# Token means issued ahead of products, and a last residual split between accumulating DMAs and VectorE

## The diff under test

It acts in four places. In the first stage the mean of tile t+1 is issued ahead of tile t's products, squares and their additions are moved between other work, x is loaded in quarters with a wait for the quarter of the buffer alone, and the stores of hT are moved out, into the second and third head of attention. The first operand of the gate units is loaded in the fifth head instead of at the end of the eighth, and its four combinations are computed by VectorE in the last steps of attention, not behind them. At the end of attention the load of seven heads' results is issued earlier, and the load of the pooled results behind the last attention store. At the end of the kernel the residual of chunks 0, 2, 4, 6, 8, 10 is added by accumulating DMAs from memory, that of the other ten by VectorE; GpSimd adds none, and ten residual chunks instead of sixteen are loaded ahead. Left out of the diff are the semaphores' declarations.

```diff
...
@@ -427,13 +426,19 @@
 
 
         nv = 0
-        for t in range(6):
+
+        def token_mean(t):
             for m in range(4):
                 p.wait_ge(dve_done, ("square add", t, 3))
                 if t >= 1:
                     p.wait_ge(act_done, ("root", t - 1))
                 ins = e.matmul(bank(7)[:, 0:TN], lhsT=mean, rhs=acc4[:, m, :], start=(m == 0), stop=(m == 3))
             ins.then_inc(pe_done, T.mark(pe_done, ("mean", t)))
+
+        token_mean(0)
+        for t in range(6):
+            if 1 <= t < 5:
+                token_mean(t + 1)
             if t == 0:
                 p.wait_ge(got_wv[0], 0)
             p.wait_ge(dve_done, ("h", t))
@@ -443,6 +448,8 @@
                 for k in range(16):
                     value_one(0, b, k, 2 + nv % 3, ("V", 0, b))
                 nv += 1
+            if t == 0:
+                token_mean(1)
             for k in range(16):
                 proj_one(0, t, k, t)
         p.wait_ge(got_wf, 0)
@@ -789,9 +796,9 @@
                                    scale=cvec[:, C_PSC + oc:C_PSC + oc + 1])
             ins.then_inc(act_done, T.mark(act_done, ("F", n)))
 
-        def squares(t):
-            for m in range(4):
-                p.wait_ge(*((got_x[t % 2], t) if t else (got_x0[m], 0)))
+        def squares(t, ms):
+            for m in ms:
+                p.wait_ge(got_x[t % 2][m], t)
                 if m == 0:
                     if t:
                         p.wait_ge(pe_done, ("mean", t - 1))
@@ -805,23 +812,33 @@
                 e.activation(out=dst[:], in_=xt[t % 2][:, 4 * m:4 * m + 4, :], func=AF.Square).then_inc(
                     act_done, T.mark(act_done, ("square", t, m)))
 
-        squares(0)
-        p.wait_ge(dve_done, "bqs")
-        for t in range(6):
+        def root(t):
             p.wait_ge(pe_done, ("mean", t))
             if t >= 2:
                 p.wait_ge(dve_done, ("h", t - 2))
             e.activation(out=rs0[t % 2][:], in_=bank(7)[:, 0:TN], func=AF.Sqrt,
                          bias=cvec[:, C_EPS:C_EPS + 1]).then_inc(act_done, T.mark(act_done, ("root", t)))
-            if t < 5:
-                squares(t + 1)
-            for b in vblocks[t]:
+
+        squares(0, range(4))
+        p.wait_ge(dve_done, "bqs")
+        root(0)
+        squares(1, range(4))
+        for t in range(6):
+            for n, b in enumerate(vblocks[t]):
                 kn = BLK[b][1]
                 p.wait_ge(pe_done, ("V", 0, b))
                 e.activation(out=V[0:kn, b, 0:4, 0:128],
                              in_=bank(2 + b % 3)[0:kn, 0:512].rearrange("p (h d) -> p h d", h=4),
                              func=AF.Copy).then_inc(act_done, T.mark(act_done, ("V", 0, b)))
+                if 1 <= t < 4 and n < 2:
+                    squares(t + 2, (2 * n, 2 * n + 1))
+            if t == 0:
+                root(1)
             item(("proj", 0, t, 16))
+            if t == 0:
+                squares(2, range(4))
+            if t < 4:
+                root(t + 2)
         p.wait_ge(dve_done, ("f", 5))
         e.activation(out=ta[:], in_=tf[:], func=AF.Abs).then_inc(act_done, T.mark(act_done, "abs"))
         p.wait_ge(act_done, "abs")
@@ -1135,7 +1152,7 @@
             for s in range(NS):
                 for it in PLAN[h][1][s]:
                     if it[0] == "proj" and it[1] >= 16:
-                        due.append([h * NS + s + (2 if h == 7 else 4), (it[1] - 16, it[2])])
+                        due.append([h * NS + s + (2 if it[:3] == ("proj", 23, 5) else 4), (it[1] - 16, it[2])])
         for a, b in zip(due[-2::-1], due[:0:-1]):
             a[0] = min(a[0], b[0])
         out = {}
@@ -1152,13 +1169,17 @@
         e.tensor_scalar(out=bqs[:], in0=cvec[:, C_BQ:C_BQ + 8], scalar1=QSCALE, scalar2=None, op0=ALU.mult).then_inc(
             dve_done, T.mark(dve_done, "bqs"))
         e.tensor_copy(out=identb[:], in_=consts[:, K_ID:K_ID + 128]).then_inc(dve_done, T.mark(dve_done, "identb"))
-        for t in range(6):
+
+        def square_adds(t):
             for m in range(1, 4):
                 p.wait_ge(act_done, ("square", t, m))
                 if m > 1:
                     p.wait_ge(dve_done, ("square add", t, m - 1))
                 e.tensor_tensor(out=acc4[:], in0=acc4[:], in1=sq4[(m - 1) % 2][:], op=ALU.add).then_inc(
                     dve_done, T.mark(dve_done, ("square add", t, m)))
+
+        square_adds(0)
+        for t in range(6):
             p.wait_ge(act_done, ("root", t))
             e.reciprocal(out=rs0[t % 2][:], in_=rs0[t % 2][:]).then_inc(dve_done, T.mark(dve_done, ("rs", t)))
             p.wait_ge(dve_done, ("rs", t))
@@ -1166,7 +1187,12 @@
                 ins = e.scalar_tensor_tensor(out=hT[:, k, t * TN:(t + 1) * TN], in0=xt[t % 2][:, k, :],
                                              scalar=cvec[:, C_G1 + k:C_G1 + k + 1], in1=rs0[t % 2][:], op0=ALU.mult,
                                              op1=ALU.mult)
-            ins.then_inc(dve_done, T.mark(dve_done, ("h", t)))
+                if k % 4 == 3:
+                    ins.then_inc(dve_done, T.mark(dve_done, ("h", t) if k == 15 else ("h part", t, k // 4)))
+                if k == 7 and 1 <= t < 5:
+                    square_adds(t + 1)
+            if t == 0:
+                square_adds(1)
         for t in range(6):
             p.wait_ge(pe_done, ("f", t))
             p.wait_ge(act_done, ("square", 5, 3))
@@ -1285,17 +1311,22 @@
                     dve_done, T.mark(dve_done, ("bp", k, g, v)))
 
         late = []
+        pieces = [(5,), (3,), (4,), (6,)]
+        last_u = 7 * NS + [s for s in range(NS) if ("proj", 23, 5, 16) in PLAN[7][1][s]][0]
+        assert last_u + 5 < 8 * NS
         for i in range(8 * NS):
             logits(i)
+            if late and i >= late[0][0]:
+                normalize(*late.pop(0)[1:])
             for c, t in DPLAN.get(i, ()):
                 difference(c, t)
-            if late and i >= late[0][0]:
-                normalize(*late.pop(0)[1:])
+            if pieces and i > last_u:
+                first_pieces("G", 0, pieces.pop(0))
             if ATT[i % NS][9]:
                 late.append((i + 2, i // NS, ATT[i % NS][0]))
         for _, h, ti in late:
             normalize(h, ti)
-        first_pieces("G", 0, (5, 3, 4, 6))
+        assert not pieces
 
 
         def sums_of(i, which):
@@ -1558,7 +1589,7 @@
             if c == 0:
                 p.wait_ge(dve_done, ("rstd", "ff norm", 2, 1))
             out_stt(2, c)
-            if c % 3 == 2:
+            if c not in BY_DMA:
                 p.wait_ge(got_r1p, 0)
                 p.wait_ge(dve_done, ("out stt", 2, c))
                 e.tensor_tensor(out=mix[:, c, :], in0=mix[:, c, :], in1=r1p[c], op=ALU.add).then_inc(
@@ -1573,6 +1604,9 @@
                 NX["B", _p[0][1], _c] = len(NX)
         if _p is not None and _p[1][0] == "out":
             NX["C", _p[0][1], _p[1][1]] = len(NX)
+    BY_DMA = (0, 2, 4, 6, 8, 10)
+    for _c in BY_DMA:
+        NX["C", 2, _c] = len(NX)
 
     def gpsimd_program(e):
         p = Port(e, T)
@@ -1816,12 +1850,10 @@
                 g = step[1]
                 for oc in range(16):
                     load_slabP(g * 32 + 19 + oc)
-        p.wait_ge(got_r1p, 0)
-        for c in range(16):
-            if c % 3 != 2:
-                p.wait_ge(dve_done, ("out stt", 2, c))
-                e.tensor_tensor(out=mix[:, c, :], in0=mix[:, c, :], in1=r1p[c], op=ALU.add).then_inc(
-                    pool_done, T.mark(pool_done, ("out", 2, c)))
+        for c in BY_DMA:
+            p.wait_ge(dve_done, ("out stt", 2, c))
+            add_from(NX["C", 2, c], c, r1S[:, (2 * 16 + c) * TW:(2 * 16 + c + 1) * TW].rearrange(
+                "p (t n) -> p t n", t=2))
 
 
     def sync_program(e):
@@ -1834,28 +1866,26 @@
         load(got_consts, 0, consts[:], consts_d[:, :])
 
         def load_x(t):
-            if t == 0:
-                for m in range(4):
-                    load(got_x0[m], 0, xt[0][:, 4 * m:4 * m + 4, :].rearrange("p k n -> p (k n)"),
-                         x[:, 4 * m * TN:4 * (m + 1) * TN])
-                return
-            if t == 1:
-                p.wait_ge(act_done, ("square", 0, 3))
-            if t >= 2:
-                p.wait_ge(dve_done, ("h", t - 2))
-                p.wait_ge(act_done, ("square", t - 2, 3))
-            load(got_x[t % 2], t, xt[t % 2][:].rearrange("p k n -> p (k n)"), x[:, t * 16 * TN:(t + 1) * 16 * TN])
+            for m in range(4):
+                if t == 1:
+                    p.wait_ge(act_done, ("square", 0, 3))
+                if t >= 2:
+                    p.wait_ge(act_done, ("square", t - 2, m))
+                    p.wait_ge(dve_done, ("h part", t - 2, m) if m < 3 else ("h", t - 2))
+                load(got_x[t % 2][m], t, xt[t % 2][:, 4 * m:4 * m + 4, :].rearrange("p k n -> p (k n)"),
+                     x[:, (16 * t + 4 * m) * TN:(16 * t + 4 * m + 4) * TN])
 
         load_x(0)
         load_x(1)
```

(44 more changed lines are left out.)

## The program it belongs to

```python
def rmsnorm(x, g):
    xf = x.astype(jnp.float32)
    y = xf * lax.rsqrt(jnp.mean(xf * xf, axis=-1, keepdims=True) + EPS)
    return (y * g.astype(jnp.float32)).astype(x.dtype)
...
def reference(...):
    r = jnp.concatenate([meta, x], axis=1)          # 16 + 2048 tokens, 2048 wide
    h = rmsnorm(r, mix_pre_g)
    z = h @ w_in + b_in                             # q, k, v, forget logits, u, g_attn, g_pool
    A = forgetting_attention(q, k, v, log_sigmoid(f_logit))
    P = multiscale_pool(u, pool_w, pool_scale)
    m = sigmoid(g_attn) * (A @ w_attn_o) + sigmoid(g_pool) * (P @ w_pool_o)
    r = r + rmsnorm(m @ w_out, mix_post_g)
    ff = conv_ffn(rmsnorm(r, ffn_pre_g), w_ffn_up, conv_w, conv_b, w_ffn_down)
    r = r + rmsnorm(ff, ffn_post_g)
    return r[:, N_META:]
```

## Where the time went without the edit

| | us |
|---|---|
| median of 3 timed runs | 4152.19 (3829.99 to 4172.53) |
| the profiled execution | 3833.73 |
| its span on the slowest core | 3832.2 |
| spans of the eight cores | 3806.2 to 3832.2 |
| PE busy | 3289.1 (86%) |
| DVE busy | 2472.0 (65%) |
| ACT busy | 1403.1 (37%) |
| POOL busy | 922.0 (24%) |

### Its profile

How to read it: one execution, slowest core, us unless ns; L and a number is a source line. 1 busy time by engine, 2 the same in 40 slices (tenths; PEclk the granted TensorE clock), 3 DMA queues, 4 the chain that set the end, 5 groups by cost and what they waited for, 6 DMA issues and landing times.

```text
span 3832.2 us, 65395 instructions; the slowest of 8 cores (3806.2 to 3832.2 us)
## 1 busy us (share of the span) xinstructions
PE 3289.1 (86%) x21709; PEld 2098.1 (55%) x21709; DVE 2472.0 (65%) x4191; ACT 1403.1 (37%) x2389; POOL 922.0 (24%) x1559
## 2 busy tenths in 40 slices
PE   4688989875698989889977898979999988899984
PEld 2255555543465656556644565645566655566652
DVE  4455445534353565366289789788859687959677
ACT  2225555543122332332244343334435244425242
POOL 0010110222121342162143122233312124312115
PEclk7699999997899999999988999999999999999997
DMA  8733212213776997898789888978988878988873
GB/s 186 124 45 67 42 41 43 42 26 77 128 126 121 183 186 131 167 212 148 140 174 193 178 181 163 186 154 186 222 163 162 157 155 176 220 171 162 160 175 99
DMA packets 226427, 543.23 MB, mean 142 GB/s; under 512 B 24872, under 2 KB 75304, under 8 KB 224424
## 3 DMA queue, kind: packets, MB, share of 16 engines
q0 software_dynamic: 108096, 319.24, 51.0%
q1 hardware_dynamic: 118000, 219.81, 19.6%
HBM read 736.25 MB, written 93.72 MB: 217 GB/s over the span
## 4 chain that ended last, share of the span: by engine, by line
PE 59%; DVE 16%; DMA 11%; issue 8%; ACT 3%; POOL 2%; SPq 1%; DVEq 0%; POOLq 0%; ACTq 0%
PE ps L604 34%; PE ps L416 7%; PE ps L636 5%; PE ps L683 5%; PE ps L423 4%; DMA slabP<-w_out 2%; DMA sums<-sS 2%; DVE up L1362 2%; PE ps L549 2%; DMA src<-w_g 2%; DVE sums L1335 2%; PE ps L478 2%; DVE act L1414 1%; DMA mix<-r1S 1%; DMA src<-w_up 1%
## 5 line engine op out<-in xcount | busy, mean ns | idle before, releaser
L604 PE MATMUL ps<-raw,sums 128*128 128x344 bf16 x2880 | 493.6, 315 | 118.1 <-DVE up L1362 77.4
L875 ACT ACTIVATE cp<-ps 128x344 f32<-128x344 f32 x630 | 283.0, 455 | 828.0 <-PE ps L604 643.5
L604 PE MATMUL ps<-bp,src 128*128 128x344 bf16 x2880 | 482.1, 310 | 24.1 <-ACT cp L875 24.0
L604 PE MATMUL ps<-raw,src 128*128 128x344 bf16 x2880 | 486.8, 313 | 0.1
L416 PE MATMUL ps<-hT,slabA 128*128 128x344 bf16 x2304 | 410.5, 320 | 58.4 <-ACT qT L758 25.3
L604 PEld LDWEIGHTS ps<-raw,sums 128*128 128x128 bf16 x2880 | 281.7, 99 | 279.1 <-issue 139.3
L604 PEld LDWEIGHTS ps<-bp,src 128*128 128x128 bf16 x2880 | 281.1, 98 | 168.4 <-issue 30.7
L604 PEld LDWEIGHTS ps<-raw,src 128*128 128x128 bf16 x2880 | 285.3, 99 | 146.1 <-issue 1.4
L1239 DVE TENSOR_TENSOR T<-ps,cq 128x512 f32<-128x512 f32 (+4 forms) x360 | 216.2, 605 | 230.8 <-PE ps L478 187.3
L838 ACT ACTIVATE PT<-T,negc 128x512 bf16<-128x512 f32 (+4 forms) x360 | 234.4, 654 | 328.6 <-DVE T L1239 161.1
L604 PE MATMUL ps<-act,src 128*128 128x344 bf16 x2112 | 340.1, 313 | 16.8 <-ACT cp L875 10.6
(11 more groups left out here) (140 smaller groups left out, 4858.8 us busy)
## 6 DMA issues: line engine op xcount, KB each, us to landing
src<-w_up POOLq DMA_DIRECT2D x88, 512.0 KB, 6.8
src<-w_g POOLq DMA_DIRECT2D x48, 768.0 KB, 10.1
src<-w_up POOLq DMA_DIRECT2D x44, 768.0 KB, 8.6
src<-w_up POOLq DMA_DIRECT2D x132, 256.0 KB, 6.9
src<-sS SPq DMA_DIRECT2D x120, 256.0 KB, 4.2
sums<-sS SPq DMA_DIRECT2D x120, 256.0 KB, 4.3
slabP<-w_ap POOLq DMA_DIRECT2D x48, 512.0 KB, 7.5
slabP<-w_out POOLq DMA_DIRECT2D x48, 512.0 KB, 7.1
```

The lines of the kernel that those rows point to most:

```text
L604: ins = e.matmul(bank(bk)[:, 0:TN], lhsT=wt[:, k * 128:(k + 1) * 128], rhs=rhs, start=(k == 0 and which in (1, 5, 2)), stop=(k == n - 1), ...
L875: e.activation(out=kept_part(i, m - 1)[:], in_=bank(i % 2)[:, 0:TN], func=AF.Copy).then_inc(act_done, T.mark(act_done, (f"copy {m}", i)))
```

## A guess before measuring

It took TensorE's waits in three places, and VectorE and GpSimd slowing each other in the last additions, as the bound. From 3833.7 us, 42 + 20 + 7 + 7 = 76, less 10 for unsized transfers, gave 3766, 8 in 10 between 3736 and 3800.

## On the chip

Change in run time: -2.5%.

The changed kernel takes 3739.4 us (median of four executions; three of them are 3731.62 to 3742.66). Against the kernel before (3829.99 and 3833.39), the ratio is 0.9752 with a 95% interval of 0.9717 to 0.9788: faster by 2.5%. Spans of the eight cores are 3710.4 to 3741.1 us.

What follows compares the result with a forecast made beforehand.

Steps and rivals of the forecast that it cites:

- five waits of 11.3 us less a few stalls: First stage: five TensorE waits make 56 us; x transfers give part back in stalls of 3 to 5; 42 us gained.
- a little: First stage: what a higher clock on TensorE's longer busy stretches was said to return, with no separate size.
- the sum: Whole kernel: 42 + 20 + 7 + 7 = 76 us gained from the undisturbed 3833.7, before taking off 10.
- 20 us of the hole go: Between attention and first gate unit: of TensorE's 30.66 us wait, 20 us go; weights' casting loads and pooled values remain.
- Six residual loads fewer ahead of the last down units: Near the end: residual loads ahead of saved sums fall from 16 to 10, closing a 7.01 us wait; 7 us gained.
- near 24 us: Last additions: length of the chain with VectorE alone, against one running from 3789.92 to 3823.30 beside GpSimd.
- The 7 us gained: Last additions: gain claimed from VectorE working without GpSimd, after allowing for stores and accumulating transfers.
- The press of stores and accumulating transfers: Last additions: sixteen stores and six accumulating transfers press on the DMA engines, leaving a gain of 7 us.
- I take off 10: Whole kernel: 10 us taken from the 76 because two terms lean on transfers that could not be sized.
- The oversized hole: TensorE's 30.66 us wait between attention and first gate unit, of which 20 us were forecast to go.
- the undersized terms: Forecast gains for the first stage (42 us), fewer residual loads (7 us) and last additions (7 us).

## Looking back

### Why the prediction was too low in its gain

Main cause of the outcome: in the first stage the mean of the next tile no longer stands behind a tile's products. The stage ends at 142.9 us and not at 190.5, which is 47.6 of some 90 us gained. With the compute order alone put back it ends at 190.5 us again; with the new order and the stores of the normalized tiles put back it ends at 156.6, so the order, with x loaded in quarters, is worth 33.9 us by itself and the stores' move 13.7 on top of it.

The prediction said 3766 us, 3736 to 3800, and saw a gain of over 2% as the less likely case, at 0.38. Measured were 3739.4, with three executions at 3731.6 to 3742.7, on and beyond the range's lower edge, and a ratio of 0.9752. Point by point:

- First stage, five waits of 11.3 us less a few stalls, "I count 42 us": right in mechanism, 47.6 measured. On one core the waits fell from 56.4 to 16.0 us. Of what was left, one stall was of the foreseen size (3.34 us ahead of a mean), and one of 9.96 us ahead of another mean was not foreseen. The higher clock gave back more than "a little": the products of the values took 62.6 us where they had taken 71.8, at a granted clock of 0.87 in place of 0.80 from 50 to 100 us. The 31.6 us between tiles and the clock of 0.68 that the prediction started from are those of a core that was granted less clock than most; on the other cores tiles began 24 to 30 us apart. That the stores' move mattered was right too, but only behind the new order: it is worth 13.7 us there and 0 with the old order.
- The step that failed is the sum: it has no term for attention, 17.5 us measured. In attention the change also moves VectorE's pool differences of the last head two steps later and the normalization ahead of them, and the prediction has neither. VectorE works in program order; while it waited for GpSimd's window sums (48.3 us in the last two heads of one core), the normalization stood behind that wait, and TensorE waited 20.6 us for it, with the change 2.7. With these two lines alone put back, attention lost 20.4 us again.
- End of attention, where TensorE waited 30.66 us (behind the first gate products, not ahead of them as the prediction has it), "20 us of the hole go": the stretch gained 7.9, and a wait of 23.91 us is left. That the store of the last attention tile was the releaser, and that the new order frees it, was right. Missed was what takes its place: the 172 KB load of the last attention piece landed after 36.4 us, since the weights' casting loads and the pooled operand were under way on the same DMA engines. With these weights held back until the operands were in, it landed in 7.0 us and the stretch shrank from 50.7 to 36.9 us.
- Six residual loads fewer ahead of the last down units, "7 us": 8.7 measured; with the old end of the kernel put back (sixteen residual loads, GpSimd's additions) 8.8 were lost.
- Last additions without GpSimd, "near 24 us" for VectorE's chain: 23.4 measured. The 7 us gained were too few, 11.4 came. The press of stores and accumulating transfers on the DMA engines, for which I took some off, was there (an output store landed after 5.4 us, not 2.4) and cost nothing that could be seen: from the last addition to the end it is 6.8 us, and it was 8.9. From the last mean to the end the kernel takes 37.6 us, and with GpSimd's additions put back 49.1, as before.
- "I take off 10" for transfers that could not be sized: this was caution and had no row behind it. Without it the sum was 3758, still short by the missing term. The oversized hole (12 too much) cancelled the undersized terms (6 + 2 + 4), and that was luck.

### What to carry to other kernels

Read every line of a diff against the waits of the engine it stands on, also the lines that look like tidying: two reordered lines in an engine's program were worth as much as the whole new end of the kernel. Where a wait is removed, look for the transfer that then comes last, and order transfers by who is needed first, across the queues of all engines. Two parts of a change can be worth nothing or much depending on each other, so a gain has to be tested with each part undone by itself. And before rows of the slowest core are used, hold its granted clock against that of the others.

### What the runs showed of the hardware

The stores of the normalized tiles are costly for their size. With them in the first stage SyncE's queue moved 25.85 MB with 73.9% of the 16 engines in 170 us, without them 17.39 MB with 42.4% in 145 us. So 8.46 MB of stores took 64 us of all engines, 132 GB/s, and the loads, mostly of x, went at 283 GB/s. The stores write rows of 688 bytes (344 values of bf16), and the 12,480 packets between the two counts say nearly the same (678 bytes a packet); what is loaded comes at 4.6 KB a packet. With the old compute order it is the same: 68.2% of 190 us with the stores and 31.6% without them, 69.5 us of all engines for 8.45 MB. No run changed the length of the rows, so that they are the reason is not shown.

VectorE and GpSimd, both with two inputs in SBUF, slow each other: VectorE's addition of 128x688 goes from 0.88 to 2.12 us, its scaling from 0.89 to 1.33 in the mean of three, GpSimd's addition from 1.63 to 2.2. Six accumulating DMAs and five more VectorE additions were cheaper than eleven additions on GpSimd.

The cores of one execution are not granted the same clock. In the first 140 us of the kernel before, two of eight had 0.68 from 50 to 100 us and the others 0.76 to 0.80, and they ended the stage 14 us later with the same waits; which cores these are changes from execution to execution.
